# Expert weights read column by column from two halves in turn, and the up bias as a product with a table on chip

### What is the reference?

```python
def clamped_swiglu_expert(xb, w_gu, b_gu, w_dn, b_dn):
    gu = xb @ w_gu + b_gu
    gate = jnp.minimum(gu[:, :D_FF_3], SWIGLU_LIMIT)
    up = jnp.clip(gu[:, D_FF_3:], -SWIGLU_LIMIT, SWIGLU_LIMIT)
    glu = gate * jax.nn.sigmoid(SWIGLU_ALPHA * gate)
    return ((up + 1.0) * glu) @ w_dn + b_dn

def moe(h, router_w, router_b, w_gate_up, b_gate_up, w_down, b_down):
    ...
    def run_block(args):
        xblk, e = args
        return clamped_swiglu_expert(xblk, w_gate_up[e], b_gate_up[e], w_down[e], b_down[e])

    yb = lax.map(run_block, (xb, blk_e)).reshape(P, D)
    ...
```

### What does the change do?

On the host, each 512 columns of the expert weights and biases for gate, up and down are laid out as the even columns first (256), then the odd ones (256). On the chip the product's moving operand is read as column 0 of the first half, column 0 of the second half, column 1 of the first, and so on, so the sums in PSUM keep the old order of columns. The splitting by ScalarE and VectorE and the loads are as before. The up bias, with 1.0 added once, goes into a table of high and low parts in SBUF, and each up panel opens with a product of that table and the picking matrix, as the gate panels do; the broadcast read for each block is gone, and so is VectorE's addition of it: its clamp now reads PSUM itself.

```diff
+def in_turn(t):
+
+    return t.rearrange("p (a b) -> p b a", a=2)
...
+        up_bias = nc.alloc_sbuf_tensor_at("ex_up_bias", [P, D], F32R, offset=r.bias_at)
...
-                norm.wait_tile(sp, DT - 1)
-                spread_up(slice(0, 1))
+                sp.wait_ge(bias_low, 1)
+                for i in range(P // NE):
+                    sp.dma_start(bias_raw[i * NE:(i + 1) * NE, :], g.extra["moe_b"][:, D:2 * D]).then_inc(up_bias_in, 16)
...
-                        if (s, i) == (3, 1):
-                            sp.wait_ge(h_done, b * 2 + 2)
-                            spread_up(bass.ds(e, 1))
...
-                    pool.wait_ge(used, after * NQ + NQ + place[2, 0] + 1)
+                    pool.wait_ge(used, after * NQ + NQ + place[3, 0] + 1)
...
                         mm = split_product(pe, bank, (of_high[:, k, :], of_low[:, k, :]),
-                                           (slots(n, 1)[:, j * PANEL:(j + 1) * PANEL],
-                                            low_piece(s)[:, k * PANEL:(k + 1) * PANEL]), k == 0 and s not in (0, 2), k == KT - 1)
+                                           (in_turn(slots(n, 1)[:, j * PANEL:(j + 1) * PANEL]),
+                                            in_turn(low_piece(s)[:, k * PANEL:(k + 1) * PANEL])), k == 0 and s >= 4, k == KT - 1)
...
-                        if s % 2 == 0:
-                            pe.matmul(psum[:, s, :], picks_bias[:, :], gate_bias[:, 256 * s:256 * s + 512], start=True, stop=False)
+                        if opening and s == 1:
+                            pe.wait_ge(up_bias_low, 1)
+                        bias = (up_bias if s % 2 else gate_bias)[:, s // 2 * PANEL:(s // 2 + 1) * PANEL]
+                        pe.matmul(psum[:, s, :], picks_bias[:, :], in_turn(bias), start=True, stop=False)
...
-                    dve.wait_ge(up_in, b * 16 + 16)
-                    dve.scalar_tensor_tensor(up[:, :], psum[:, 2 * c + 1, :], 1.0, bias_up[:, 512 * c:512 * c + 512], ALU.add, ALU.add)\
-                        .then_inc(up_taken, 1)
+                    dve.tensor_scalar(up[:, :], psum[:, 2 * c + 1, :], 1.0 + SW_LIMIT, 1.0 - SW_LIMIT, ALU.min, ALU.max).then_inc(up_taken, 1)
                     dve.wait_ge(up_taken, b * 2 + c + 3)
-                    dve.tensor_scalar(up[:, :], up[:, :], 1.0 + SW_LIMIT, 1.0 - SW_LIMIT, ALU.min, ALU.max).then_inc(product, 1)
-                    dve.wait_ge(product, b * 2 + c + 1)
...
+                def split_up_bias():
+                    dve.wait_ge(up_bias_in, 16 * P // NE)
+                    dve.tensor_scalar(up_bias[:, :], bias_raw[:, :], 1.0, None, ALU.add).then_inc(up_bias_high, 1)
+                    dve.wait_ge(up_bias_high, 1)
+                    dve.scalar_tensor_tensor(up_bias[NE:2 * NE, :], bias_raw[NE:2 * NE, :], 1.0, up_bias[NE:2 * NE, :].bitcast(F32),
+                                             ALU.add, ALU.subtract).then_inc(up_bias_low, 1)
...
+def halves_apart(w):
+
+    return w.reshape(w.shape[:-1] + (-1, PANEL // 2, 2)).swapaxes(-1, -2).reshape(w.shape)
```

More of the change, by code:

```diff
@@ L2471, in expert_stage @@
         PART = KT * PANEL // PARTS
-        high, bias_up = r.high, r.bias[:, 0:D]
+        high = r.high
+        up_bias = nc.alloc_sbuf_tensor_at("ex_up_bias", [P, D], F32R, offset=r.bias_at)
         gate_bias = nc.alloc_sbuf_tensor_at("ex_gate_bias", [P, D], F32R, offset=r.bias_at + 4 * D)
@@ L2494, in expert_stage @@
         used, high_ready, low_ready = (sem(n) for n in ("used", "high_ready", "low_ready"))
-        x_turned, x_high, x_low, up_in = (sem(n) for n in ("x_turned", "x_high", "x_low", "up_in"))
-        gate_taken, up_taken, product, h_done, h_turned, a_high, a_low, y_done, y_out = (sem(n) for n in (
-            "gate_taken", "up_taken", "product", "h_done", "h_turned", "a_high", "a_low", "y_done", "y_out"))
+        x_turned, x_high, x_low = (sem(n) for n in ("x_turned", "x_high", "x_low"))
+        gate_taken, up_taken, h_done, h_turned, a_high, a_low, y_done, y_out = (sem(n) for n in (
+            "gate_taken", "up_taken", "h_done", "h_turned", "a_high", "a_low", "y_done", "y_out"))
         bias_in, bias_high, bias_low, owner_set, picks_set = (sem(n) for n in ("bias_in", "bias_high", "bias_low", "owner_set", "picks_set"))
+        up_bias_in, up_bias_high, up_bias_low = (sem(n) for n in ("up_bias_in", "up_bias_high", "up_bias_low"))
         passed, table_set = (sem(n) for n in ("passed", "table_set"))
@@ L2548, in _ @@
                     sp.dma_start(piece(s)[:, half_of(i)], g.extra["moe_w"][s, :, half_of(i)]).then_inc(landed[s][i], 16)
-                def spread_up(e):
-                    sp.dma_start(bias_up, g.extra["moe_b"][e, D:2 * D].partition_broadcast(P)
-                                 .rearrange("p a f -> p (a f)")).then_inc(up_in, 16)
                 def store_y(b):
@@ L2969, in expert_block @@
                             take_plan()
+                        if opening and n == 2:
+                            split_up_bias()
                     take_up(b, 1)
@@ L3561, in lay_out @@
         "router_b": np.ascontiguousarray(i["router_b_3"]),
-        "moe_w": moe_w.reshape(NE * 6, P, KT * PANEL),
-        "moe_b": np.concatenate([i["b_gate_up_3"][0], i["b_down_3"][0]], axis=1),
+        "moe_w": halves_apart(moe_w).reshape(NE * 6, P, KT * PANEL),
+        "moe_b": np.concatenate([halves_apart(i["b_gate_up_3"][0]), i["b_down_3"][0]], axis=1),
     }
```

### What does the profiler show before the change?

One profiled execution on the slowest core, in us unless ns is written; L12 is line 12 of the kernel. 1 busy time (PEld: TensorE's weight loads), 2 busy tenths in 40 slices (PEclk: granted clock), 3 DMA queues, 4 the chain that ended last, 5 costly groups with the idle time before them and its releaser, 6 DMA issues. The chain is left out here.

```text
span 3233.9 us, 40774 instructions
## 1 busy us (share of the span) xinstructions
PE 3073.2 (95%) x14356; PEld 2474.9 (77%) x14356; DVE 1923.7 (59%) x2190; ACT 1702.2 (53%) x2270; POOL 751.7 (23%) x409
## 2 busy tenths in 40 slices
PE   7988999998999999989999898999999999999987
PEld 6755778877877787768888776888888888888853
DVE  3247533343376604360032547999999999999973
ACT  4334534333566523332231425877887887887752
POOL 2400144442433243324444330000000000000020
PEclk9987999999999999989999998999999999999998
DMA  4236022222221222212222718999999999999960
GB/s 152 104 137 254 27 78 104 104 79 104 79 74 57 79 91 79 105 52 89 93 104 104 289 61 320 406 410 401 406 407 407 401 407 407 403 406 408 401 257 37
DMA packets 93434, 677.48 MB, mean 209 GB/s; under 512 B 10048, under 2 KB 10432, under 8 KB 32800
## 3 DMA queue, kind: packets, MB, share of 16 engines
q1 hardware_dynamic: 82320, 634.33, 50.2%
q0 software_dynamic: 6912, 25.17, 2.0%
q10 hardware_dynamic: 4112, 16.78, 1.3%
HBM read 637.97 MB, written 38.27 MB: 209 GB/s over the span
## 5 line engine op out<-in xcount | busy, mean ns | idle before, releaser
L143 POOL TENSOR_TENSOR ring_low<-ring,mix_ring_high 128x1024 fp32r<-128x1024 f32 x120 | 291.9, 2468 | 455.3 <-ACT mix_ring_high L138 455.3
L227 PE MATMUL psum<-mix_high,mix_ring_high 128*128 128x512 f32 x864 | 343.1, 397 | 13.1 <-DVE h_low L521 8.6
L229 PE MATMUL psum<-mix_high,ring_low 128*128 128x512 f32 x864 | 337.2, 390 | 0.0
L228 PE MATMUL psum<-h_low,mix_ring_high 128*128 128x512 f32 x736 | 287.4, 391 | 0.0
L143 POOL TENSOR_TENSOR ring_low<-ring,ff_ring_high 128x1024 fp32r<-128x1024 f32 x72 | 175.0, 2462 | 401.5 <-ACT ff_ring_high L138 224.6
L227 PE MATMUL psum<-ex_high,ex_rows_high 128*128 128x512 f32 x640 | 252.0, 394 | 1.2 <-DVE ring_low L2950 1.2
L229 PE MATMUL psum<-ex_high,ex_rows_low 128*128 128x512 f32 x640 | 249.3, 390 | 0.0
L2950 DVE TENSOR_TENSOR ring_low<-ring,ex_high 128x2048 fp32r<-128x2048 f32 x96 | 214.5, 2289 | 34.8 <-ACT ex_high L2777 34.4
L138 ACT ACTIVATE mix_ring_high<-ring 128x1024 fp32r<-128x1024 f32 x124 | 121.0, 1048 | 214.9 <-DMA ring<-wstream 214.9
L2950 DVE TENSOR_TENSOR ex_more_low<-ex_more,ex_high 128x2048 fp32r<-128x2048 f32 x96 | 217.0, 2288 | 0.0
L2950 DVE TENSOR_TENSOR ex_more_low<-ex_more,ex_high_in_x 128x2048 fp32r<-128x2048 f32 x96 | 216.9, 2287 | 0.0
(11 more groups left out here) (606 smaller groups left out, 7261.4 us busy)
## 6 DMA issues: line engine op xcount, KB each, us to landing
ex_more<-moe_w SPq DMA_DIRECT2D x256, 1024.0 KB, 7.8
ring<-wstream SPq DMA_DIRECT2D x87, 2048.0 KB, 8.3
ring<-moe_w SPq DMA_DIRECT2D x128, 1024.0 KB, 8.3
y_rows<-mx_zero ACTq DMA_DIRECT2D x1, 16384.0 KB, 50.5
ex_bias<-moe_b SPq DMA_DIRECT2D x32, 512.0 KB, 6.4
y_rows<-ex_y SPq DMA_DIRECT2D x32, 512.0 KB, 8.2
x<-xt SPq DMA_DIRECT2D x8, 256.0 KB, 5.3
rel<-rel_bias SPq DMA_DIRECT2D x1, 2048.0 KB, 9.5
```

The source lines that it names most:

```text
L143: e.tensor_tensor(low, full, high.bitcast(F32), ALU.subtract).then_inc(self.low_ready, 1)
L227: pe.matmul(out, a[0], b[0], start=start, stop=False)
L228: pe.matmul(out, a[0], b[1], start=False, stop=False)
L229: return pe.matmul(out, a[1], b[0], start=False, stop=stop)
```

### How fast was the old version?

| what | value |
| --- | --- |
| time before, median of 3 | 3238.77 us (3238.11 to 3241.34) |
| the profiled execution's own time | 3235.76 us, span 3233.9 us |
| TensorE busy | 3073.2 us (95%), 14356 matmuls |
| VectorE busy | 1923.7 us (59%) |
| ScalarE busy | 1702.2 us (53%) |
| granted TensorE clock, mean | 0.969 |
| read from and written to DRAM | 637.97 MB and 38.27 MB |

### Did it help?

The kernel now needs 1.0% less time.

The change makes the kernel faster by about 1%: 3205.5 us median of 4 runs (3204.17 to 3207.86), where the kernel before has 3238.4 us (4 runs); the ratio is 0.990, with a 95% interval from 0.9884 to 0.9916. It saves 33 us.

What follows compares the result with a forecast made beforehand. The prediction took TensorE's product stream in the expert loop as the bound. A shorter step saves 46.7 us and 64 new products cost 13.9 us, so 33 us less: 3205 us, range 3185 to 3258 us.

Steps and rivals of the forecast that it cites:

- first step: Expert loop: TensorE's products and transposes fill a block of 34.91 us; 146 products at about 0.227 us are 33.1 us.
- the 32 cycles: Each TensorE product takes 544 cycles for 512 columns, 32 over one a column, said to belong to how it is fed.
- The guess of 10 ns less a product: Expert loop: alternating columns may hide most of the extra cycles; 4672 products at 10 ns less save 46.7 us.
- The picture behind it: Expert products: if sequential column reading costs the extra 32 cycles, alternating may hide most; hiding all gives about 3190 us.
- the way to the slower side: Expert products: each jump between halves costs a read; 1.5 times the step, 530 us more, about 3780 us; slower overall 0.32.
- The two new products a block: Up-bias table products on TensorE's path, 64 in all: 14.5 us at 0.227 us each, 13.9 us at 0.217 us.
- less DMA traffic and less VectorE work: Expert loop: 0.5 MB a block less for DMA, 0.69 us twice a block less for VectorE; nothing gained by itself.
- room for a faster TensorE: Expert loop: the relief of the DMA engines and VectorE lets TensorE run faster; no time was put on it.
- the caution that loads at 409 GB/s: Expert loop: if all 32 cycles go, loads of 13.6 MB in 33.3 us might begin to hold TensorE back.
- the sum: Whole kernel: 46.7 us less from the shorter step and 13.9 us more for new products, 33 us less: 3205 us.

### Why was the prediction right, and where it was not?

The main cause of the measured 33 us is the step between TensorE's products in the expert loop: 0.2158 us instead of 0.2267 us, because the moving columns are read one at a time from two places in turn. 4672 products at 0.0109 us are 51 us. The table of the up bias is a cost on TensorE, but without it most of the 51 us don't arrive: VectorE's chain would then hold a block at 34.55 us, where the whole change has 33.74 and the kernel before 34.91.

The prediction's first step was that TensorE's stream of products fills a block (no wait of TensorE stands in the loop, before or after), and that the 32 cycles beyond one a column belong to how a product is fed. Both held. With only the reading order changed the step fell to 0.2158 us at once, with the DMA engines as busy as before; with half as many rows in the stationary operand it was 0.230 us in sequence and 0.216 us in turn, so loading that operand isn't what costs the cycles. The guess of 10 ns less a product was too small by 0.9: 10.9 were measured, 26 of the 32 cycles. The Trainium skill ("TensorE: Matmul & The Clock Gate", Back-to-back issue gap) lists 518 cycles for an isolated product of 512 columns at 2.4 GHz; by that number the trace agrees after the change (0.2158 x 2400 = 518) and not before it (544).

The picture behind it, that sequential reading costs and a jump may hide it, was only part of the truth. Read in turn from places 16 bytes to 1 KB apart, the step is 0.216 us; from places 8 bytes apart it is 0.227 us, the same as in sequence. From four places in turn it is 0.283 us, and in runs of 16 or 2 columns 0.240 and about 0.33 us. So the way to the slower side that the prediction named, a step 1.5 times as long because each jump costs a read, did not come in the order chosen, but steps of nearly that size (0.33 us) do in orders near it. That the chosen order is the fast one was a guess: no trace had shown it. The Trainium skill ("SBUF — State Buffer", the note on cachelines under Door 1) has lines of 16 bytes and a penalty for each access that crosses to a new line. The length of 16 bytes fits the border between 8 and 16 bytes apart. The penalty doesn't fit: the fast order crosses at every column, as the four quarters do, and is faster than the sequence; and runs of 16 columns cross no more often than the sequence, once in four columns, and are slower. So here the measurement decides. What in the memory favours two alternating places over one and over four stays open.

The two new products a block cost what was forecast: 64 x 0.2158 = 13.8 us, where 13.9 were named. With the table alone and columns in sequence a block took 0.5 us more, two products of 0.227 us.

The prediction said that less DMA traffic and less VectorE work give nothing by themselves, but leave room for a faster TensorE. The first half held: with the table alone the kernel took 3259.6 us, 23 us more than before. The second half is where most of the result hangs, and it was not priced. Its size was misread as well: the addition's 0.69 us twice a block were counted, but the clamp takes 0.68 us from PSUM where it took 0.43 from SBUF, so VectorE saves 0.46 us twice. Without the table, the reading in turn gave only 9 us (3227.6 us): a block stopped at 34.55 us, because VectorE's chain of 12 low parts, bias, clamp and product, with two waits for ScalarE (0.78 and 1.20 us), is that long; TensorE waited 0.9 us in each block for VectorE's product. The room needed is VectorE's, not the loads': with the bias row's traffic taken away and VectorE's work left, the block stayed at 34.55 us; with the traffic left and VectorE's addition taken away (the output then lacks the up bias), it fell to 33.64 us and the kernel to 3197.3 us in one run. So the caution that loads at 409 GB/s might begin to hold a block of 33.3 us back named the wrong engine: they ran at 421 GB/s without a wait of TensorE, and VectorE's 33.63 us would have been in the way first. In the whole change, TensorE needs 33.74 us a block and VectorE about 33.63 (34.55 - 0.92); the two are almost level, and by this estimate a still shorter step would have gained 0.1 us a block at most.

One term of the sum was missing. Ahead of the loop VectorE waits 2.2 us for the table's rows and spends 1.9 us on splitting them, between two steps on which the first block depends. TensorE starts on that block 3.7 us later. VectorE's later steps slip as much, the row numbers for the next gather among them, and TensorE waits 4.6 us for gathered rows instead of 0.7. The first block's part became 6.0 us longer in the change, and 6.7 us longer with the table alone; with the reading in turn alone it was 0.5 us shorter.

The sum as measured: 51 us less, 14 more for the new products, and about 7 more in the first block (6 us longer where 1 us shorter was due) make 30 us less, beside 33 by the medians. The forecast of 3205 us was partly luck: a step that was 0.9 ns a product better than assumed (4 us) stood against the missing 7 us, the sum itself (3238.8 - 32.8) gives 3206 rather than 3205 us, and runs of one kernel spread by 4 us and more.

### What carries over to other kernels?

When an operand is streamed at 2.4 GHz, measure the step between starts and divide it by the columns: here 5% hid in a stream that the profile calls 100% busy, and the order of reading gave it back. After speeding up the engine that sets the time, look at the length of the next engine's chain in a period, its hand-offs included, and not at its busy share: a VectorE at 94% was the limit, and DMA engines at 1.00 were not. And two parts of a change can make a kernel 9 us faster and 23 us slower apart, and 33 us faster together, so a part that loses when it is tried alone isn't thereby useless.

### What did the runs show of the hardware?

- The step depends on the clock's level. At a granted clock of 0.50 it was 0.427 us both in sequence and in turn, 512 cycles of 1.2 GHz; only at 2.4 GHz did the sequence cost 32 cycles more. The timeline in the first block at that level and a window around it (the clock is the third number from the end), before:

```profile
1998.66 0.63 PE L227 MATMUL psum<-ex_high_in_x,ex_rows_high 128*128 128x512 f32 x1
1999.09 0.63 PE L228 MATMUL psum<-ex_more_low,ex_rows_high 128*128 128x512 f32 x1
...
1998.00:1999.50 1.50, 1.50 (x5) 1.23 (x5) 1.50 (x2) 0.00 (x0) 0.00 (x0) 0.50 0.00 0
```

and after:

```profile
1985.52 0.63 PE L233 MATMUL psum<-ring_low,ex_rows_high 128*128 128x512 f32 x1
1985.94 0.63 PE L234 MATMUL psum<-ex_high,ex_rows_low 128*128 128x512 f32 x1
...
1985.40:1987.00 1.60, 1.60 (x5) 1.24 (x5) 1.43 (x7) 0.21 (x1) 0.00 (x0) 0.50 0.06 26
```

- At 2.4 GHz two alternating places of the moving operand 16 bytes to 1 KB apart are faster than one (0.216 against 0.227 us for 512 fp32r columns); 8 bytes apart there is no gain, and four places are slower (0.283 us).
- A DMA share of 1.00 to 1.01 stood beside 404 GB/s in the whole change, 408 with the reading in turn alone and 421 without VectorE's addition, each over 250 us of the same loop, and TensorE waited for no load in any of them. So the share doesn't say that the loads are the limit.
